# The sparse branch of a decoder layer: value products with the values as stationary side, exponentials in two parts as 256 moving columns, and another order in the first and last steps

**Profiler page.** How to read it: one execution, slowest core, us unless ns; L and a number is a source line. 1 busy time by engine, 2 the same in 40 slices (tenths; PEclk the granted TensorE clock), 3 DMA queues, 4 the chain that set the end, 5 groups by cost and what they waited for, 6 DMA issues and landing times.

```text
span 516.4 us, 6986 instructions; the slowest of 8 cores (512.4 to 516.4 us)
## 1 busy us (share of the span) xinstructions
PE 505.2 (98%) x2625; PEld 419.6 (81%) x2625; DVE 353.8 (69%) x460; ACT 314.4 (61%) x452; POOL 92.9 (18%) x50
## 2 busy tenths in 40 slices
PE   7999999979999999999999999999999999999997
PEld 4998876867888888778888888888987787888885
DVE  3876799667433703837554465669898889998993
ACT  3946896668310232441263448797998579988880
POOL 1000000000004536656533027900000000000000
PEclk9999999989999999999999999999999999999999
DMA  8970846886624121352061329979989999999951
GB/s 224 325 246 4 203 164 191 229 270 190 204 82 111 64 83 42 89 161 81 1 193 53 83 67 239 284 197 316 323 245 328 333 336 331 310 339 334 319 182 41
DMA packets 30461, 100.89 MB, mean 195 GB/s; under 512 B 5643, under 2 KB 5899, under 8 KB 30428
## 3 DMA queue, kind: packets, MB, share of 16 engines
q1 hardware_dynamic: 30428, 100.45, 62.8%
HBM read 98.79 MB, written 0.60 MB: 192 GB/s over the span
## 4 chain that ended last, share of the span: by engine, by line
PE 83%; ACT 6%; DVE 5%; DMA 4%; issue 2%; SPq 0%; ACTq 0%; DVEq 0%
PE bank L302 62%; PE bank L1608 4%; ACT wh L267 2%; PE bank L1593 2%; DMA xt<-xt 2%; DMA w<-nsa_wk 2%; PE bank L318 1%; PE bank L1202 1%; PE bank L1565 1%; DVE wl L279 1%; PE bank L1843 1%; PE bank L642 1%; PE bank L1569 1%; PE bank L644 1%; PE bank L1925 1%
## 5 line engine op out<-in xcount | busy, mean ns | idle before, releaser
L279 DVE TENSOR_TENSOR wl<-stage,wh 128x1024 fp32r<-128x1024 f32 (+1 forms) x129 | 151.9, 1215 | 31.2 <-ACT wh L267 30.7
L267 ACT CAST wh<-stage 128x1024 fp32r<-128x1024 f32 (+1 forms) x140 | 141.5, 1047 | 37.3 <-PE bank L302 37.2
L302 PE MATMUL bank<-wh,hH 128*128 128x512 f32 (+2 forms) x272 | 106.4, 391 | 2.4 <-DVE hL L942 1.4
L302 PE MATMUL bank<-wh,hL 128*128 128x512 f32 (+2 forms) x272 | 102.7, 378 | 0.0
L302 PE MATMUL bank<-wl,hH 128*128 128x512 f32 (+2 forms) x272 | 102.7, 378 | 0.0
L279 POOL TENSOR_TENSOR wl<-stage,wh 128x1024 fp32r<-128x1024 f32 x26 | 62.5, 2416 | 31.3 <-ACT wh L267 30.1
L265 POOL TENSOR_TENSOR wh<-stage,one 128x1024 fp32r<-128x1024 f32 x15 | 28.4, 1896 | 210.5 <-PE bank L302 210.5
L302 PEld LDWEIGHTS bank<-wh,hH 128*128 128x128 f32 x272 | 51.5, 189 | 15.1 <-DVE wl L279 2.7
L302 PEld LDWEIGHTS bank<-wl,hH 128*128 128x128 f32 x272 | 51.3, 189 | 9.0
L302 PEld LDWEIGHTS bank<-wh,hL 128*128 128x128 f32 x272 | 51.5, 189 | 7.6 <-issue 0.2
L302 PE MATMUL bank<-hH,wh 128*128 128x512 f32 x128 | 51.4, 402 | 0.4 <-DVE wl L279 0.4
(11 more groups left out here) (326 smaller groups left out, 857.0 us busy)
## 6 DMA issues: line engine op xcount, KB each, us to landing
stage<-w_up SPq DMA_DIRECT2D x32, 512.0 KB, 17.3
stage<-w_down SPq DMA_DIRECT2D x32, 512.0 KB, 18.7
stage<-w_mg SPq DMA_DIRECT2D x24, 512.0 KB, 6.4
stage<-w_gv SPq DMA_DIRECT2D x8, 512.0 KB, 11.4
stage<-w_gk SPq DMA_DIRECT2D x8, 512.0 KB, 5.3
stage<-w_sk SPq DMA_DIRECT2D x8, 512.0 KB, 3.5
stage<-w_sv SPq DMA_DIRECT2D x8, 512.0 KB, 3.3
table<-bias_rev SPq DMA_DIRECT2D x8, 512.0 KB, 5.2
```

Source lines behind the costliest of these rows:

```text
L267: ins = eng.copy(dst, src)
L279: eng.tensor_tensor(WL[x_.part][:, :, 0:n], staged(x_), WH[x_.part][:, :, 0:n].bitcast(F32), ALU.subtract).then_inc(w_low[x_.part], 1)
L302: last = pe.matmul(dst, lhs, rhs, start=(j == 0 and n == 0), stop=(j == g.nslots - 1 and n == 5))
```

**Starting point.**

| what | value |
|---|---|
| median of 3 runs | 519.59 us (517.17 to 587.41) |
| time of the profiled execution | 518.22 us |
| its span (slowest core, core 1) | 516.4 us |
| spans of the other cores | 512.4 to 514.6 us |
| TensorE busy | 505.2 us (98%) |
| VectorE busy | 353.8 us (69%) |
| ScalarE busy | 314.4 us (61%) |
| GpSimd busy | 92.9 us (18%) |
| sparse branch, in the trace of core 1 | about 231 to 348 us |

**Reference program.**

```python
p = _masked_softmax(s, m)                                    # compressed keys, 63 of them
o_cmp = jnp.einsum('bqgrn,bngd->bqgrd', p, v_cmp)
imp = ...                                                    # their sums choose 8 of 16 blocks
p = _masked_softmax(s, ...)                                  # selected blocks
o_slc = jnp.einsum('bqgrl,bqgld->bqgrd', p, v_sel)
p = _masked_softmax(s, ...)                                  # window of 512 keys
o_win = jnp.einsum('bqgrk,bkgd->bqgrd', p, v_w)
o = gi[..., 0:1] * o_cmp + gi[..., 1:2] * o_slc + gi[..., 2:3] * o_win
```

**Change tried.** What is different in `sparse_attention`:

- The values are split in two parts next to each other in a new tile `kvR`: 64 columns high (`value_high`, two casts on ScalarE) and 64 columns low (`value_low`, two subtractions on VectorE). They are the stationary side, 128 columns in float32r.
- The turned exponentials are split too: ScalarE's copy of a turned half writes the high part, and a new VectorE step `turn_low` writes the rest from the same bank. Both lie side by side in `pT[half]`, so one product has 256 moving columns.
- The product comes out with head dimensions as rows (64 of the high values, 64 of the low ones) and 2 x 128 columns. A new VectorE step `sum_output` adds the two halves of columns into `oT`, and a new TensorE step `back` multiplies `oT` with two stacked identities, which adds the two halves of rows and puts the queries back as rows.
- `turn` waits for `turn_low` as well as for ScalarE's copy, since both read the bank. `values` is made in two halves, each as soon as its half is split.
- The order in TensorE's steps: `values` of the first half stand right behind the scores, `values` of the second half behind the first turn, a unit stands between them and the next turn, and `back` ends the step. Step 2 has 2 units instead of 3, step 3 has 5 instead of 3, and the last step 1 instead of 2. In the last step the unit comes first, and `back` stands between the two stick-breaking scores.
- The factor of a head is made with `tensor_scalar` instead of `tensor_tensor`.
- Low parts of two weight slots (`lows_here[N]`) go from VectorE to GpSimd. One high part per step stands between the exponential and the second half's copy on ScalarE.

```diff
-            FILL = [4, 4, 3, 3] + [2] * (N - 2)
+            FILL = [4, 4, 2, 5] + [2] * (N - 2)
...
-            lows_here = {N: highs[N - 1], N + 1: highs[N] + highs[N + 1]}
-            by_vector = lows_here[N] + lows_here[N + 1]
+            by_vector = highs[N] + highs[N + 1]
+            lows_here = {N + 1: by_vector}
...
+                    if lows_until[n]:
+                        pe.wait_ge(t_low, lows_until[n])
...
-                        for i in range(n):
-                            last = pe.matmul(dst, pT[u % 2][:, i, :], kv[:, t0 + i, c0:c0 + ND], start=(i == 0), stop=(i == n - 1))
+                    pe.wait_ge(t_low, lows_until[turn_of[u, n]] + 1)
+                    if n == 0:
+                        pe.wait_ge(o_out, u)
...
+                    for i in range(m):
+                        last = pe.matmul(bank[OUT][:, 0:2 * P], kvR[:, t0 + a + i, c0:c0 + 2 * ND],
+                                         pT[n][:, i, :, :].rearrange("p e c -> p (e c)"), start=(a + i == 0), stop=(a + i == nk - 1))
                     last.then_inc(pv, 1)
+
+                def back(u):
+                    pe.wait_ge(o_sum, u)
+                    pe.matmul(bank[OUT][:, 2 * P + (u % 4) * ND:2 * P + (u % 4 + 1) * ND], oT[:, :], two_idents[:, :],
+                              start=True, stop=True).then_inc(o_back, 1)
...
+                def turn_low(u, n):
+                    dve.wait_ge(t_out, turn_of[u, n] + 1)
+                    m = turns[turn_of[u, n]][2]
+                    dve.tensor_tensor(pT[n][:, 0:m, 1, :], bank[TURN][:, 0:m * P].rearrange("p (j c) -> p j c", j=m),
+                                      pT[n][:, 0:m, 0, :].bitcast(F32), ALU.subtract).then_inc(t_low, 1)
...
+                def sum_output(u):
+                    dve.wait_ge(pv, 2 * u + 1)
+                    if u > 1:
+                        dve.wait_ge(o_back, u - 1)
+                    dve.tensor_reduce(oT[:, :], bank[OUT][:, 0:2 * P].rearrange("p (e c) -> p c e", e=2), AX.X, ALU.add).then_inc(o_sum, 1)
...
                     if 2 <= s <= N:
                         factor(s - 1)
-                    if s >= 2:
+                    if s > 2:
+                        sum_output(s - 2)
+                        if s <= N:
+                            turn_low(s - 1, 0)
+                    if s > 2:
                         add_output(s - 2)
+                    if 2 <= s <= N:
+                        turn_low(s - 1, 1)
+                    if s == 2:
+                        value_low(2, KV_KS, KV_VS, 0)
```

More of the change, by code:

```diff
@@ L1613, in _ @@
                     if s == N + 1:
-                        values(N - 1)
+                        for x_ in todo:
+                            product_unit(pe, *x_, hH, hL)
+                        values(N - 1, 0)
+                        values(N - 1, 1)
                         for i in range(4):
@@ L1657, in _ @@
                         last.then_inc(q_turned, 1)
-                    if 1 <= s <= N:
-                        turn(turn_of[s - 1, 0])
-                    if s >= 2:
-                        values(s - 2)
-                    if 1 <= s <= N:
-                        turn(turn_of[s - 1, 1])
-                    if s == N:
-                        for x_ in todo[1:]:
-                            product_unit(pe, *x_, hH, hL)
+                    turn(turn_of[s - 1, 0])
+                    values(s - 2, 1)
+                    for x_ in todo[1:2] if s == N else todo[1:]:
+                        product_unit(pe, *x_, hH, hL)
+                    turn(turn_of[s - 1, 1])
+                    if s > 2:
+                        back(s - 2)
+                    for x_ in todo[2:] if s == N else ():
+                        product_unit(pe, *x_, hH, hL)
                 pe.wait_ge(o_out, N)
@@ L1705, in _ @@
                 act.wait_ge(g_turned, 1)
-                act.copy(grev[:, :], bank[TURN][:, 0:24]).then_inc(g_ok, 1)
+                act.copy(grev[:, :], bank[TURN][:, 0:24]).then_inc(expand_gates_values, 1)
                 for s in range(N + 2):
@@ L1776, in factor @@
                     g = 3 * h + (2 if kind == "win" else 1)
[L1777 removed]
+                    link(dve.tensor_scalar(share[:, n:n + 1], rowsum[:, n:n + 1], grev[:, g:g + 1], None, ALU.mult))
                 def cmp_normal():
@@ L1822, in _ @@
                         front(s)
+                    if s == 0:
+                        link(dve.tensor_tensor(two_idents[:, :], const("ident")[:, 0:ND], const("ident")[:, ND:2 * ND], ALU.add))
+                    if s == 1:
+                        value_low(1, KV_KW, KV_VW, WT0)
                     if s == 2:
+                        turn_low(1, 0)
+                        add_output(0)
                         choose()
```

112 lines of the change are left out of this document (68 added, 44 removed).

**After the run.** New time over old: 0.9925, so faster.

| | time | span | ratio to the kernel before |
|---|---|---|---|
| before | 519.59 us, median | 516.4 | 1 |
| changed, first comparison | 514.79 us, median of 7 (514.09 to 515.52) | 513.0 | 0.9925, 95% interval 0.9899 to 0.9951 |
| changed, second | profiled 515.11 | 513.3 | 0.9950, 0.9934 to 0.9966 |
| changed, third (another chip than the second) | profiled 514.69 | 512.9 | 0.9938, 0.9921 to 0.9955 |

The change is faster by 0.5 to 0.75%, 2.6 to 3.9 us. The forecast was 516.2 (511.5 to 520.5). Some executions ran with the cores of one die at a lower clock and take 10 us and more longer; ratios leave them out, and where I give one time of a variant it is its profiled execution.

The account below looks back on a forecast made before the run. TensorE's own work was taken to bound the sparse branch. From 518.2 us: 5.5 less work, plus 0.9 loop stalls, 0.6 late steps, 0.5 first steps and 1.5 at the end gave 516.2 (511.5 to 520.5).

Parts of the forecast that it names:

- TensorE's work: Sparse branch: new value products save 10.3 us, `back` costs 3.5, slower float32r products 1.3; 5.5 less (2 to 7).
- The slower product between float32 and float32r: Float32r product behind a float32 group takes 0.31 instead of 0.23, now twice a step: about +1.3 us.
- Rival D: Value products: an old one costs only its columns, 0.107, so the new one brings nothing; 527.5 us, chance 0.01.
- The loop: Between second turns, VectorE's 5.1 us against TensorE's 4.96: late in seven of thirteen steps, 0.9 us (0 to 5).
- rival A: Sparse branch: cover holds nearly everywhere, casts meet no copy, the end costs 0.5; 513.2 us, chance 0.2.
- rival B: Sparse branch: VectorE's loop becomes the bound, 0.6 longer in 14 steps, +6; 521.5 us, chance 0.17.
- Factor: VectorE's one-column instruction in the sparse branch: old form entered at its mean 0.613 us, as `tensor_scalar` 0.16.
- First steps: Early sparse branch: `value_low` waits for GpSimd, `choose` and the penalty's turn come later; +0.5 us (0 to 2.5).
- Late steps: From step 12 on, ScalarE's weight casts ahead of the second half's copy delay its low part; +0.6 us (0 to 2).
- The end: Behind the last `back`: TensorE waits for softplus parts that VectorE makes after four low parts; 1.5 us (1 to 2.5).

Follow-up runs that it names:

- single-part run: Kernel before with its old value-product shape, exponentials and values rounded once to float32r, their low parts left out: ratio 0.9885 (0.9862 to 0.9909).
- doubled sum: Changed kernel with sum_output's reduction made twice in 15 of 16 pieces, the first result unused: ratio 1.0009 (0.9989 to 1.0028).
- old factor: Changed kernel with the factor of a head made by tensor_tensor again: ratio 1.0057 (1.0041 to 1.0073), changed kernel on the same chip 0.9950.
- better end: Changed kernel, of four last low parts one ahead of the sum, one on GpSimd; one weight slot split a step later: ratios 0.9926 and 0.9915.

**Why the prediction was right, and which terms were off.**

The forecast was 516.2, 2.0 below the profiled execution of before; the changed one took 514.79, 3.4 below, 0.8 of that ahead of the change. The mechanism held: less work for TensorE, a loop through VectorE that is late by a tenth of a microsecond in about half of the steps, a loss at the end. Its terms were off in both directions, and part of the hit is that their errors cancelled.

**TensorE's work**, forecast 5.5 less. The product was 0.12 (0.117 forecast): 104 of them 12.5 us. `back` was 0.17, not 0.216: 2.7 in place of 3.5. The slower product between float32 and float32r was read wrongly. I took it from starts (0.31 against 0.23), and by starts it is there twice a step. In the chain, which goes by ends, the old product behind a turn took its usual 0.23, and in the changed kernel only the one behind `back` is slower: 0.28 to 0.29, or 0.05 to 0.06 in each of 15 steps, 0.8 instead of 1.3. That makes 22.5 - 12.5 - 2.7 - 0.8 = 6.5 less. The step that carried it, that an old product is bound by its stationary side, is confirmed by the single-part run and the two narrow lines beside it. Rival D falls, and with it the four passes of the Trainium skill ("FP8 and Floating Point Precision", section "TensorE Precision Notes") as a price for narrow products; for 512 columns they agree with the earlier trace rows.

**The loop.** Forecast were seven steps late by about 0.13 each, 0.9 us. The trace has seven late by about 0.1 and one by 0.37, 1.1 us, most of it hidden from the list of waits. The forecast's sign for rival A, no waits at 1602, nearly stands in that list (one of 0.2), and A is false all the same: the cover doesn't hold everywhere. Single terms were off. I added durations of VectorE's instructions, 5.1, but they overlap: the maximum of 1.22 is followed after 1.13, the sum of 0.42 after 0.35 to 0.39. From the end of one second turn (276.51) to the end of the next first low part (281.31) it was 4.8, where TensorE's own work was the 4.96 counted. Two things brought the sum back. The hand-over to TensorE, which I had at 0.05, is 0.10. And a turn that nothing holds starts 0.16 before the recorded end of the product ahead of it, so TensorE is ready after 4.8 and not 4.96. That the errors met is luck. Why the one turn (286.89) was later than the others stays open. The doubled sum confirms that nearly nothing is over. B would have needed a loop 0.3 longer, and the old factor is just such a thing.

**Factor.** As `tensor_scalar` 0.21 instead of 0.16, which is nothing. But I had entered the old form by its mean, 0.613, as if each were so long. It was 0.16 in most and up to 2.07 us in a few, and it is the few that stop the loop. The number in the sum was harmless, since the changed kernel has the good form; as a reading of the earlier trace rows it missed what mattered most.

**First steps**, 0.5 forecast: the penalty's turn came 0.1 late, the rest had cover. The five units of step 3 are that cover, worth 2.9 us on a core whose clock stays up and 4.3 in the measured time; the text on the change lists them, and the sum gave them no price. **Late steps**, 0.6 forecast: where second turns wait from step 12 on, they wait the same 0.1 as in earlier steps, so no cost of the cast ahead of the copy is seen.

**The end** is the term that was mis-sized most: 1.5 forecast (1 to 2.5), 2.4 measured. The first wait, 1.35 and a slow product behind it, was as computed. Not foreseen was the second, 0.52 and again a slow product. The chain shows why it had to come: from the first softplus parts to the second VectorE needs 347.70 to 353.10, 5.4 us (two low parts, `argument`, softplus), while TensorE has 4.8 of work. Before, the lead of 2.4 us at the first one paid for that; once it is spent, the difference is waited for. My sum stopped at the first wait.

Altogether the sparse branch brought 5.0 (3.5 forecast: 5.5 less 0.9, 0.6 and 0.5), the end took 2.4 (1.5), and the sum is 2.6 where the forecast had 2.0: 1.5 too little on the one side, 0.9 too little on the other. The terms above give 6.5 - 1.1 - 0.1 = 5.3 for the branch; the 0.3 between that and 5.0 I can't assign.

One sum of the forecast was added wrongly: that of rival B, 518.2 - 5.5 + 6 + 3, is 521.7, not 521.5. It decides nothing.

**What to carry to other kernels.**

Price a narrow matmul by its weight load before its columns: if both operands are split in parts, put the parts side by side in the moving columns. An engine that moves into a loop with TensorE has to be read by the highest duration of each of its instructions, not the mean; the few that another engine holds up decide. A list of waits that shows nothing doesn't prove slack either, where the records of one engine overlap: compare starts, or lengthen the loop by a known piece and see how much arrives. And follow a late engine past the first wait: where its own chain from one hand-over to the next is longer than the other's work, the lead it had was what paid for it.

**What the runs showed of the hardware.**

- VectorE's `tensor_tensor` with both inputs in SBUF stood still until GpSimd's running instruction ended (0.16 to 2.15 us for one column), while `tensor_scalar` on the same tiles (0.212 to 0.216) and `tensor_tensor` with one input in a bank (0.68 to 0.69) were not held up.
- The same holds for weight slots, and in both directions. From the better end, GpSimd and VectorE in order of time:

```profile
338.33 3.05 POOL L279 TENSOR_TENSOR wl<-stage,wh 128x1024 fp32r<-128x1024 f32 x1 [1.07 <-ACT wh L267]
...
340.55 1.92 DVE L279 TENSOR_TENSOR wl<-stage,wh 128x1024 fp32r<-128x1024 f32 x1
```

  VectorE's low part, 1.22 alone, took 1.92, and GpSimd's ended 0.83 behind its start. GpSimd's, 2.40 alone, took 3.05, and a low part of VectorE ended 0.83 behind its start. So here too the one that came second seems to have stood until the other ended.
- The idle stretch of 2.36 us in TensorE was followed by the lower clock level on four of eight cores, that of 2.65 us on two of eight; idle stretches of 1.35 us on none. The same program and the same gap can cost one core nothing more and another 1.6 to 2.9 us.
